# A seven-product second FFN matmul in three of four passes, with the weight sums made one pass ahead

### What is the reference?

```python
D_MODEL = 1024; BATCH = 4; SEQ = 4096; DEPTH = 2; D_FF = 4 * D_MODEL

for i in range(DEPTH):
    ...                                       # token-mixing block
    merged = gates[:, :, 0] * ya + gates[:, :, 1] * yb
    x = x + rmsnorm(merged @ w_o[i], post_mix_g[i])
    h = rmsnorm(x, pre_ffn_g[i])
    f = jnp.square(jax.nn.relu(h @ w_ff1[i])) @ w_ff2[i]
    x = x + rmsnorm(f, post_ffn_g[i])
    gate = jax.nn.sigmoid(x @ w_ple_gate[i])
    e = p[i] @ w_ple_proj[i]
    x = x + rmsnorm(gate * e, post_ple_g[i])
```

### What was edited?

- The seven products are used in passes 1, 2 and 3 (`SEVEN = 1`), the plain form in pass 0 alone.
- The weight sums of a layer are made one pass ahead of their first use: those of layer 1 in pass 0, those of layer 0 in pass 1. Their inputs are no longer the FF2 blocks in `WB` but pieces loaded for the purpose (`load_parts`, two DMAs a piece, on GpSimd's queue) into `PARTS`, a part of tile B's buffer U6 that is free at that time; there is one such buffer, and the next piece is loaded when the sums of the last are made.
- The eight `weight_sums` move from the second FFN matmul to the branch projections (pieces 0 to 2) and the first FFN matmul (pieces 3 to 7).
- The products come in the order M2, M4, M5, M1, M7, M3, M6, so that tile A's results are complete before M3 and M6; t6 is written to another buffer; squares, part additions and copies are reordered to follow.

```diff
@@ -29,8 +29,10 @@
 
 (U0, U1, Z0, V0, V1, GA0, Z1, GA1, GB0, GB1, POOLW, PA0, PA1, PB0, PB1, O0, O1) = range(17)
 FF1, FF2, GATE0, PROJ, GATE1 = 17, 25, 33, 34, 35
-M2, M4, M5, M3, M1, M7, M6 = range(7)
+M2, M4, M5, M1, M7, M3, M6 = range(7)
 SLOT0 = NBLK
+SEVEN = 1
+PARTS_AT = {PB1: (0,), O0: (1,), O1: (2,), FF1: (3,), FF1 + 6: (4, 5, 6), FF1 + 7: (7,)}
 SUMS_OF = {M2: 0, M5: 1, M1: 2, M7: 3, M6: 4}
 SHORT_BLKS = (POOLW, PROJ)
 V_PREMIX, V_POSTMIX, V_PREFFN, V_POSTFFN, V_POSTPLE, V_PSCALE, V_LNG, V_LNB = range(8)
@@ -115,9 +117,9 @@
 
 def block_order(p):
 
-    if p < L:
+    if p < SEVEN:
         return list(range(NBLK))
-    return [j for j in range(FF2) if j != POOLW] + [SLOT0 + n for n in range(14)] + list(range(GATE0, NBLK))
+    return [j for j in range(FF2) if p < L or j != POOLW] + [SLOT0 + n for n in range(14)] + list(range(GATE0, NBLK))
 
 
 STREAM = [(p, j) for p in range(NPASS) for j in block_order(p)]
@@ -202,7 +204,7 @@
 
 def ffo_chunk(s, p, n):
 
-    return (IN_ORDER if p < L else (ODD_EVEN, EVEN_ODD)[s])[n]
+    return (IN_ORDER if p < SEVEN else (ODD_EVEN, EVEN_ODD)[s])[n]
 
 
 def sq_parts(dc):
@@ -267,6 +269,7 @@
         NMR = sb("NMR", [128, 2, 5], F32)
         PS = es.enter_context(nc.psum_tensor("PS", [128, 8, 512], F32))
         S = (Stream(sb, A), Stream(sb, B))
+        PARTS = S[B].U[6][:, 0:4096].rearrange("p (a c) -> p a c", a=4)
         PB = [t[:, :].bitcast(BF16).rearrange("p (c t) -> p c t", c=2) for t in (S1, S2)]
 
         XH = S[A].flat(5, 0, 1024).rearrange("p (c t) -> p c t", c=8)
...
@@ -421,11 +425,11 @@
                     if i in (M2, M4, M5):
                         ends = {M2: (aW(p, 2 * r + 1),), M4: (dW(p, r),), M5: (dW(p, 4 + r),)}[i]
                     else:
-                        ends = (dW(p, {M3: 9 + 2 * r, M1: 17 + 2 * r, M7: 24 + r, M6: 28 + r}[i]),)
+                        ends = (dW(p, {M1: 9 + 2 * r, M7: 16 + r, M3: 21 + 2 * r, M6: 28 + r}[i]),)
                     b = block(p, SLOT0 + 2 * i + r // 2)
                     bk = banks(1, *ends)[0]
                     tile["W", A, p, 4 * i + r] = [bk]
-                    s, c0 = {M2: (A, 0), M4: (A, 16), M5: (B, 16), M3: (B, 0), M1: (A, 0), M7: (A, 16), M6: (B, 0)}[i]
+                    s, c0 = {M2: (A, 0), M4: (A, 16), M5: (B, 16), M3: (B, 0), M1: (A, 0), M7: (A, 16), M6: (B, 16)}[i]
                     for k in range(16):
                         if i == M2:
                             q.wait_ge(*dF[A](p, k))
@@ -687,11 +691,12 @@
                     ff2(B, 6)
                     ff2(B, 7)
                 else:
-                    for i in (M2, M4, M5, M3, M1, M7):
+                    for i in (M2, M4, M5, M1, M7):
                         seven(p, i)
-                    seven(p, M6, [0])
+                    seven(p, M3, [0])
                     sums(A, p, FFO)
-                    seven(p, M6, [1, 2, 3])
+                    seven(p, M3, [1, 2, 3])
+                    seven(p, M6)
                 ple(A, p, lambda: sums(B, p, FFO))
                 ple(B, p, lambda: sums(A, p, PLE))
                 if p + 1 < NPASS:
...
@@ -1030,6 +1035,8 @@
                 relu(A, p, *range(24, 32))
                 relu(B, p, *range(24, 32))
                 if p < L:
+                    q.wait_ge(*dSum(p, 7))
+                if p < SEVEN:
                     for s, oc in ((A, 0), (A, 1), (B, 0), (B, 1), (A, 2), (A, 3), (A, 4), (B, 2), (B, 3), (B, 4),
                                   (A, 5), (A, 6), (A, 7)):
                         o_chunk(s, p, FFO, oc)
@@ -1049,16 +1056,16 @@
                     squares(A, p, FFO, 3)
                     for r in range(4):
                         part_copy(p, M5, r)
-                    squares(B, p, FFO, 0, 1, 2, 3)
                     squares(A, p, FFO, 4, 5, 6, 7)
-                    squares(B, p, FFO, 4)
+                    squares(B, p, FFO, 0)
                     rsqrt(A, p, FFO)
-                    squares(B, p, FFO, 5)
-                    x_copy(A, p, 0, 1, 2)
-                    squares(B, p, FFO, 6)
-                    x_copy(A, p, 3, 4, 5)
-                    squares(B, p, FFO, 7)
-                    x_copy(A, p, 6, 7)
+                    squares(B, p, FFO, 1)
+                    x_copy(A, p, 0, 1)
+                    squares(B, p, FFO, 2)
+                    x_copy(A, p, 2, 3)
+                    squares(B, p, FFO, 3)
+                    x_copy(A, p, 4, 5, 6, 7)
+                    squares(B, p, FFO, 4, 5, 6, 7)
                 rsqrt(B, p, FFO)
                 sigmoid_table()
                 gate(A, p, 0, 1, 2)
...
@@ -1402,9 +1409,11 @@
                 e.tensor_tensor(out=t, in0=t, in1=hidden(A, 4 * n), op=ALU.add).then_inc(dT7.hit(p, n), 1)
 
             def t6(p, n):
-                q.wait_ge(*mW(p, 4 * M3 + 3))
-                t = hidden(B, 4 * n)
-                e.tensor_tensor(out=t, in0=t, in1=hidden(A, 4 * n), op=ALU.add).then_inc(dT6.hit(p, n), 1)
+                q.wait_ge(*mW(p, 4 * M5 + 3))
+                q.wait_ge(*dT3(p, n))
+                q.wait_ge(*dT1(p, n))
+                e.tensor_tensor(out=hidden(B, 16 + 4 * n), in0=hidden(B, 4 * n), in1=hidden(A, 4 * n), op=ALU.add).then_inc(
+                    dT6.hit(p, n), 1)
 
             def part_add(p, i, r):
 
@@ -1418,33 +1427,30 @@
                 elif i == M5:
                     q.wait_ge(*aW(p, 12 + r))
                     e.tensor_tensor(out=a0, in0=a0, in1=src, op=ALU.subtract).then_inc(dW.hit(p, 4 + r), 1)
+                elif i == M1:
+                    q.wait_ge(*dW(p, 4 + r))
+                    e.tensor_tensor(out=a0, in0=a0, in1=src, op=ALU.add).then_inc(dW.hit(p, 8 + 2 * r), 1)
+                    q.wait_ge(*aW(p, 2 * r + 1))
+                    e.tensor_tensor(out=b1, in0=b1, in1=src, op=ALU.add).then_inc(dW.hit(p, 9 + 2 * r), 1)
+                elif i == M7:
+                    q.wait_ge(*dW(p, 8 + 2 * r))
+                    e.tensor_tensor(out=a0, in0=a0, in1=src, op=ALU.add).then_inc(dW.hit(p, 16 + r), 1)
                 elif i == M3:
                     q.wait_ge(*aW(p, 12 + r))
-                    e.tensor_tensor(out=b0, in0=b0, in1=src, op=ALU.add).then_inc(dW.hit(p, 8 + 2 * r), 1)
-                    e.tensor_tensor(out=b1, in0=b1, in1=src, op=ALU.add).then_inc(dW.hit(p, 9 + 2 * r), 1)
-                elif i == M1:
+                    e.tensor_tensor(out=b0, in0=b0, in1=src, op=ALU.add).then_inc(dW.hit(p, 20 + 2 * r), 1)
                     q.wait_ge(*dW(p, 9 + 2 * r))
-                    e.tensor_tensor(out=a0, in0=a0, in1=src, op=ALU.add).then_inc(dW.hit(p, 16 + 2 * r), 1)
-                    e.tensor_tensor(out=b1, in0=b1, in1=src, op=ALU.add).then_inc(dW.hit(p, 17 + 2 * r), 1)
-                elif i == M7:
-                    q.wait_ge(*dW(p, 16 + 2 * r))
-                    e.tensor_tensor(out=a0, in0=a0, in1=src, op=ALU.add).then_inc(dW.hit(p, 24 + r), 1)
+                    e.tensor_tensor(out=b1, in0=b1, in1=src, op=ALU.add).then_inc(dW.hit(p, 21 + 2 * r), 1)
                 else:
-                    q.wait_ge(*dW(p, 17 + 2 * r))
+                    q.wait_ge(*dW(p, 21 + 2 * r))
                     e.tensor_tensor(out=b1, in0=b1, in1=src, op=ALU.add).then_inc(dW.hit(p, 28 + r), 1)
 
             def weight_sums(p, *every):
 
                 for n in every:
-                    r, at = n // 2, n % 2 * 1024
                     if n:
-                        q.wait_ge(s_sum[p], 16 * n)
-                    for j in (FF2 + 2 * r, FF2 + 2 * r + 1):
-                        i = BLOCK_AT[p, j]
-                        q.wait_ge(w_in[i % NWBUF].h, 16 * (i // NWBUF + 1))
-                    u, v = (BLOCK_AT[p, FF2 + 2 * r + h] % NWBUF for h in range(2))
-                    a11, a12 = WB[:, u, at:at + 1024], WB[:, u, 2048 + at:3072 + at]
-                    a21, a22 = WB[:, v, at:at + 1024], WB[:, v, 2048 + at:3072 + at]
+                        q.wait_ge(s_sum[1 - p], 16 * n)
+                    q.wait_ge(*s_part(p, n))
+                    a11, a12, a21, a22 = (PARTS[:, i, :] for i in range(4))
                     e.tensor_tensor(out=OB[:, SUMS_OF[M2], :], in0=a21, in1=a22, op=ALU.add)
                     e.tensor_tensor(out=OB[:, SUMS_OF[M5], :], in0=a11, in1=a12, op=ALU.add)
                     e.tensor_tensor(out=OB[:, SUMS_OF[M1], :], in0=a11, in1=a22, op=ALU.add)
@@ -1548,9 +1554,15 @@
                 sgu_gate(B, p, 6, 7)
                 pool(B, p, 7)
                 pa(A, p, *range(8))
+                if p < L:
+                    weight_sums(p, 0)
                 pa(B, p, *range(8))
+                if p < L:
+                    weight_sums(p, 1)
                 pb(A, p, 0, 1, 2, 3)
                 pb(B, p, 0, 1, 2, 3)
+                if p < L:
+                    weight_sums(p, 2)
                 pb(A, p, 4, 5, 6, 7)
                 for oc in (0, 2, 4, 6):
                     o_copy(A, p, MIX, oc)
@@ -1616,21 +1628,29 @@
                 ffn_eps(B, p, 0)
```

(81 more changed lines are left out.)

### What did one profiled run look like?

The page is one execution under the profiler, slowest core; times in us unless marked ns, Lnnn a source line. Parts: engine busy times, 40 slices in busy tenths (PEclk is TensorE's granted clock), DMA queues, the critical chain, the costliest instruction groups (busy, mean ns, idle before and its releaser), DMA issues.

```text
span 2101.0 us, 30832 instructions; the slowest of 8 cores (2075.3 to 2101.0 us)
## 1 busy us (share of the span) xinstructions
PE 2001.6 (95%) x10616; PEld 1019.6 (49%) x10616; DVE 1250.8 (60%) x1985; ACT 846.5 (40%) x1354; POOL 89.6 (4%) x167
## 2 busy tenths in 40 slices
PE   6999999996999999999699999999989999999986
PEld 4566656664555444444344444444434444444432
DVE  2767584324675858533386584845568576664567
ACT  4452163211756307421175621733156450553225
POOL 0000000000000000000000000000000000000000
PEclk9999999998999999999899999999999999999998
DMA  8446336596544453468688333354553453443542
GB/s 194 73 69 123 61 63 100 105 153 124 102 79 71 94 98 61 79 117 145 141 205 213 74 81 61 66 106 108 153 100 61 71 111 67 75 71 90 153 109 81
DMA packets 50630, 215.65 MB, mean 103 GB/s; under 512 B 3888, under 2 KB 7088, under 8 KB 32176
## 3 DMA queue, kind: packets, MB, share of 16 engines
q0 software_dynamic: 25520, 160.45, 41.4%
q1 hardware_dynamic: 24416, 52.15, 9.5%
q10 hardware_dynamic: 544, 1.08, 0.2%
HBM read 315.38 MB, written 33.55 MB: 166 GB/s over the span
## 4 chain that ended last, share of the span: by engine, by line
PE 77%; DMA 10%; DVE 6%; issue 3%; ACT 3%; DVEq 0%; ACTq 0%; SPq 0%; POOLq 0%
PE PS L394 49%; PE PS L411 10%; PE PS L437 9%; DMA wsum<-SG 8%; PE PS L501 5%; PE PS L454 1%; PE PS L542 1%; ACT U1A L741 1%; ACT U1B L741 1%; DMA WB<-wst 1%; PE PS L460 1%; PE PS L510 1%; PE PS L528 1%; DVE U1B L1335 1%; DVE SG L1449 0%
## 5 line engine op out<-in xcount | busy, mean ns | idle before, releaser
L394 PE MATMUL PS<-U0A,WB 128*128 128x512 bf16 (+2 forms) x2304 | 402.0, 333 | 2.3 <-ACT U56A L822 1.7
L394 PE MATMUL PS<-U0B,WB 128*128 128x512 bf16 x1792 | 395.6, 379 | 0.0
L394 PEld LDWEIGHTS PS<-U0A,WB 128*128 128x128 bf16 x2304 | 223.9, 98 | 166.0 <-issue 3.4
L394 PEld LDWEIGHTS PS<-U0B,WB 128*128 128x128 bf16 x1792 | 174.0, 98 | 203.5
L867 ACT ACTIVATE TMP<-PS 128x512 f32<-128x512 f32 (+1 forms) x256 | 150.7, 598 | 238.5 <-PE PS L394 213.9
L741 ACT ACTIVATE U1A<-PS 128x512 f32<-128x512 f32 (+1 forms) x48 | 27.7, 601 | 303.1 <-PE PS L411 216.8
L1772 POOL DMA_DIRECT2D WB<-wst x121 | 64.0, 530 | 1654.2 <-PE PS L394 1014.2
L1448 DVE TENSOR_TENSOR SG<-WB 128x1024 bf16<-128x1024 bf16 x16 | 11.1, 691 | 140.5 <-DMA wsum<-SG 140.5
L394 PE MATMUL PS<-U3B,WB 128*128 128x512 bf16 x384 | 88.8, 383 | 0.0
L394 PE MATMUL PS<-U3A,WB 128*128 128x264 bf16 (+1 forms) x512 | 88.0, 328 | 0.0
L454 PE MATMUL PS<-U1A,ONEB 128*128 128x264 bf16 (+1 forms) x128 | 29.1, 346 | 47.2 <-DVE U1A L1335 32.5
(11 more groups left out here) (269 smaller groups left out, 3170.5 us busy)
## 6 DMA issues: line engine op xcount, KB each, us to landing
WB<-wst POOLq DMA_DIRECT2D x123, 1024.0 KB, 10.4
wsum<-SG SPq DMA_DIRECT2D x16, 1280.0 KB, 11.4
WB<-wsum POOLq DMA_DIRECT2D x20, 1024.0 KB, 6.2
WB<-wst POOLq DMA_DIRECT2D x8, 512.0 KB, 7.0
wfold<-WB SPq DMA_DIRECT2D x4, 1024.0 KB, 4.6
outT<-XA SPq DMA_DIRECT2D x16, 256.0 KB, 3.7
outT<-XB SPq DMA_DIRECT2D x16, 256.0 KB, 6.2
WB<-wfold POOLq DMA_DIRECT2D x4, 1024.0 KB, 6.1
```

The source lines that it names most:

```text
L394: m = e.matmul(PS[:, bk, 0:w], WB[:, b, k * kstride + fi * 128: k * kstride + (fi + 1) * 128], rhs(k, c0, c0 + w), start=(k == 0), stop=(k ...
```

### What were the times without the change?

| what | before |
|---|---|
| median of 3 runs | 2101.42 us (2098.83 to 2101.95) |
| the profiled execution | 2102.51 us; span of the slowest core 2101.0 us |
| spans of the 8 cores | 2075.3 to 2101.0 us, granted clock 0.984 to 0.990 |
| TensorE matmul busy | 2001.6 us (95%), 10616 matmuls |
| VectorE busy | 1250.8 us (60%) |
| ScalarE busy | 846.5 us (40%) |
| `wsum<-SG` stores, 1280 KB each, x16 | median 11.4 us from issue to landing |
| `WB<-wst` loads, 1024 KB each, x123 | median 10.4 us from issue to landing |
| one addition of `weight_sums`, 128x1024 bf16 (L1448) | 691 ns; VectorE idle before the 16 of this line: 140.5 us, until a `wsum<-SG` store |

### What did the forecast say?

TensorE was taken to bound the kernel (2001.6 us busy of 2101). From 2101.4 us, 55 us of gains came off, with 12 us of costs set against them, giving 2058 us; range 2035 to 2085 us.

### Did it help?

Slower: a run takes 4.9% more time than it did.

| what | before | after |
|---|---|---|
| median | 2100.43 us (2098.83 to 2101.95, 4 runs) | 2202.18 us (2190.08 to 2217.14, 4 runs) |
| ratio | | 1.0488 (95% interval 1.0423 to 1.0553): slower |
| profiled execution, span of its slowest core | 2102.51 us, 2101.0 us | 2217.14 us, 2215.6 us |
| granted clock of the cores | 0.984 to 0.990 (the profiled execution) | 0.959 to 0.969 (all runs) |

A forecast was written before the change was run, and what follows sets the result against it.

The forecast's parts named there:

- The gains: Over passes 0 to 3: old waits, slow restarts, fewer matmuls and new product order together save 55 us.
- the old stall at the close of passes 0 and 1: Second FFN matmul's end: TensorE waits twice, about 16 us each, on VectorE's sum of squares; 32.5 us fall away.
- the new order of the products: Seven matmul groups instead of three between A's sum and use: 8 us gained in passes 2 and 3, 3 charged to pass 1.
- The 64 fewer matmuls: Pass 1 issues 448 large matmuls instead of 512, saving 14 us.
- the quicker restarts: After the waits closing passes 0 and 1, 64 matmuls return from 16.07 to 13.8 us: 2.2 us twice, 4 us.
- the interval from one sum to the next: First FFN matmul: previous store, fresh piece in the single buffer and 3.3 us of sums give 14 to 16 us.
- what these intervals cost: At worst 8 to 16 us a pass in first FFN matmul, some 3 in branch projections; 12 us subtracted for both passes.
- eight banks ahead: First FFN matmul: TensorE may run eight banks ahead of VectorE, covering 14 us.
- The way to the other side: First FFN matmul: load and store slow each other to 20 us or more, 28 us lost a pass, 2106 us; slower 0.06.

### Why was the prediction wrong?

**The outcome and its cause.** The kernel got 4.9% slower (2202.18 against 2100.43 us) where 2058 us was forecast. The cause is the weight sums in their new places. Each of them stands in VectorE's order between operations that free TensorE's PSUM banks, and waits there for a fresh piece of weights, which is loaded only after the sum before it, and loaded while that sum's result is being stored. Three kernels with the rest of the change kept show what each part costs. With one load and one sum a pass it took 2050.19 us (0.978 of before, 0.9761 to 0.9799). With all eight sums and stores but one load a pass it took 2117.18 us, 67 us more. With all loads and sums but the stores moved behind the last sum it took 2119.37 us in one run, 69 us more. With loads and stores between the sums it is 2202.18 us, 152 us more.

**Point by point.**

- *The gains, forecast at 55 us, were right in kind and a little too large.* The kernel with one sum a pass measured 46 us by its ratio (42 to 50). In its profile TensorE's waits are 34.9 us fewer than before (48.1 against 83.0 us), and 32.5 us of them are the old stall at the close of passes 0 and 1. The waits for tile B's squares, for which the new order of the products was to gain 5 us net, fell only from 17.9 to 15.9 us. The 64 fewer matmuls and the quicker restarts were not timed one by one.
- *The first step that failed: the interval from one sum to the next, put at 14 to 16 us.* It was read from the kernel before, where only a store had to land (9 to 20 us), as if the new load ran beside it for nothing. It measured 23.8 us on average in pass 1's first FFN matmul and 23.0 us in pass 0's. With the loads taken away but for one it was 14.2 and 15.5 us, with the stores moved behind the last sum 14.9 and 15.8 us: either transfer alone gives just the interval that was forecast, and only the two together give what was measured. Together each is slower: in pass 1's stretch the load landed in 16.5 us beside stores and in 8.5 us without them, the store in 14.1 us beside loads and in 9.4 us without them.
- *The second step that failed: what these intervals cost, put at 12 us in all.* The two kernels that kept to the forecast interval still lost 67 and 69 us, so with the interval right and the gains as measured the forecast would still have been 55 us too low, and 2117 us lies outside its range (2035 to 2085 us). The sum counted 8 to 16 us a pass in the first FFN matmul and 3 us in the branch projections, and then took off enough to leave 12 us, because a store was to be nearer 9 us. With the store alone its median was 9.7 us, and even so TensorE waited 32.9 us on relu squares and 21.3 us in the branch projections, in both passes together. The remaining 13 us of the 67 are not waits; an estimate from the profiles (spans 68.7 us apart, waits 55.6 us apart) puts them down to the clock, granted at 0.980 against 0.991, to which the costs gave nothing.
- *The branch projections were never worked out.* The forecast let TensorE run eight banks ahead everywhere, 14 us. In pass 0, where a tile of A with its halo takes two banks, it filled all eight in 7.36 us and then stood for 16.6 us until the first product behind a sum. In pass 1 one wait of 11.5 us was for the result of VectorE itself, which the output projection reads; free banks cover nothing there. With intervals of 23 to 25 us this term, 3 us in the forecast, cost 47.1 us.
- *In the first FFN matmul the rule for an interval held, within some 10 us for both passes.* TensorE makes five tiles in 8.6 us between two sums and has eight banks, so four intervals are covered up to some 48 us. In the changed kernel the intervals of both passes exceed that by 91 us, and the waits on relu squares are 93.0 us. With the store alone they exceed it by 22.8 us, and the waits are 32.9 us: single long intervals (20.3 and 20.4 us) cost more than the average says. In all 140.1 us of the changed kernel's waits lie in the two places. The clock was lower too: 0.77 granted in pass 1's stretch, where 249 ns a matmul instead of 215 ns cost another 6.9 us.
- *The way to the other side was named and mis-sized.* "Load and store slow each other to 20 us or more" is what happened. It was priced at 28 us a pass, 2106 us in all. By the forecast's own rule 20 us cost 4 x 20 - 48 = 32 us a pass, and an interval of 23 us 44 us, 88 us for two passes, and the same trouble was not counted in the branch projections. So the unlikely side was given 0.06 and a time 96 us too low.

**What the runs rule out.** It is not the shape of the pieces: the same bytes in rows four times as long landed 3.6 us sooner, but the kernel was still 4.65% slower than before (ratio 1.0465, 1.0440 to 1.0490). Nor is it the serial order alone: with a second piece buffer the ratio was 1.0324 (1.0297 to 1.0351), and the DMA engines were busy 0.91 of the time in that stretch as in the changed kernel. And the place of the sums matters as much as their length: with sums 3 to 7 about 12 tiles apart instead of 5, the waits on relu squares fell from 93.0 to 5.5 us and the ratio to 1.0224 (1.0171 to 1.0276). There 18.8 us of waits for weight blocks took part of it back, and 34.7 us in the branch projections stayed. How the loss divides between serial order and shared bandwidth is known only roughly: the second buffer took back a third of the 4.9% and no more. No run kept all the sums but moved them out of the branch projections.

On the sharing the Trainium skill has the rule in "DMA: Bandwidth & Descriptors", section "Issuing engines are not separate DMA queues": transfers started by different engines run on the same 16 DMA engines and interleave. By that rule the load from GpSimd's queue and the store from SyncE's queue had to be added up and not laid side by side. The traces agree: 8.5 us for the load and 9.4 us for the store alone, 16.5 and 14.1 us together.

### What carries over to other kernels?

When a buffer's content must be fetched, used and written out before the next can start, work out the interval for all transfers of one round together, with the load as slow as it is beside the store, and compare it with the time that the busiest engine needs for the work placed between two rounds, plus what its free banks cover. Count the banks in each place by themselves, and count no cover where the next block reads what the waiting engine makes. If the interval is longer, every round costs the difference. Here fewer rounds gave the most (0.978 of before, in a kernel that leaves out seven of the eight sums a pass), and of the two that keep them all wider spacing gave more than a second buffer (1.022 against 1.032). A wait that looks ugly where it stands, such as the two of 16 us at the end of a pass (32.5 us), may be cheap beside the same chain placed among operations that free the busiest engine's banks: there, with the store as the only transfer, it cost 32.9 + 21.3 = 54.2 us of waits.

### What did the runs show of the hardware that was not expected?

- The same 1 MB piece (two loads of 512 KB each, as written) took 8.5 us to land in the kernel whose stores were sent later, and 16.5 us beside 1280 KB stores from another queue. The stores slowed beside the loads as well: their median over the span was 9.7 us with one load a pass and 13.5 us with eight. It need not be a store: the first piece of pass 0 had none beside it in the changed kernel, but two weight blocks, and took 16.86 us:

```profile
196.97 16.86 DMA U56B<-wst
```

- The DMA engines showed a busy share of 0.91 at only 139 GB/s in the stretch of the changed kernel, and 0.82 at 168 GB/s where the pieces came in rows of 8 KB instead of 2 KB written:

```profile
951.00:1031.00 80.00, 50.55 (x205) 20.94 (x203) 24.46 (x41) 12.54 (x21) 7.25 (x13) 0.83 0.82 168
```

  A full share is thus no sign that bytes move at the highest rate.
- Short stalls in a row went with a lower clock: with TensorE idle for 44.2 of 95 us, in four waits of 6.3 to 14.0 us and one of 1.2 us, the granted clock of the stretch was 0.77, where the kernel with one sum a pass kept 0.991 to 0.994 over its span.
